# Head of a decoder trunk: every second chunk of the modulation matvec moved from VectorE to TensorE

## What was changed

A semaphore `head_mm` counts the chunks that TensorE has used. TensorE multiplies the odd chunks of each of the four head units by the column `cs[:, j]`, with the chunk's blocks of 128 columns as weights, and accumulates in the eight columns of PSUM bank 7; the reduction of the accumulator then adds to the same columns. VectorE does the even chunks and raises `ada_step` by two for each. SyncE waits for the engine that used the slot. `stt` is VectorE's multiply-and-add of two operands, `UCH` is 16 and `UG` is 8.

```diff
--- before.py
+++ after.py
@@ -197,6 +197,7 @@
         raw_free = sem("raw_free")
         xhi_ready, xlo_ready = sem("xhi_ready"), sem("xlo_ready")
 
+        head_mm = sem("head_mm")
         head_full = [sem(f"head_full{s}") for s in range(HEAD_SLOTS)]
         acc_zero, acc_bias = sem("acc_zero"), sem("acc_bias")
         ada_step = sem("ada_step")
@@ -314,6 +315,13 @@
             n = n % HEAD_SLOTS
             return ring[:, n, :] if n < RING else ada_w[:, n - RING, :]
 
+        def head_used(eng, n):
+
+            if n % 2:
+                eng.wait_ge(head_mm, n // 2 + 1)
+            else:
+                eng.wait_ge(ada_step, n + 2)
+
         block = ctx.enter_context(nc.Block())
 
         @block.sync
@@ -322,13 +330,13 @@
             sp.dma_start(cst[:, :], consts[:, :]).then_inc(cst_in, 16)
             for n in range(HEAD_UNITS * UCH):
                 if n >= HEAD_SLOTS:
-                    sp.wait_ge(ada_step, n - HEAD_SLOTS + 1)
+                    head_used(sp, n - HEAD_SLOTS)
                 sp.dma_start(head_slot(n), ada_d[n, :, :]).then_inc(head_full[n % HEAD_SLOTS], 16)
                 if n == 2 * HEAD_SLOTS:
                     sp.dma_start(xs[:, :, :], x.rearrange("b (t p) d -> p (b t) d", p=P)).then_inc(x_in, 16)
 
             for s in range(RING):
-                sp.wait_ge(ada_step, max(n for n in range(HEAD_UNITS * UCH) if n % HEAD_SLOTS == s) + 1)
+                head_used(sp, max(n for n in range(HEAD_UNITS * UCH) if n % HEAD_SLOTS == s))
                 sp.dma_start(ring[:, s, :], stream[s, :, :]).then_inc(ring_full[s], 16)
             with sp.Fori(1, DEPTH * CYCLES) as cyc:
                 for s in range(RING):
@@ -533,8 +541,22 @@
                     m.then_inc(w_used, 1)
 
             pe.wait_ge(cst_in, 16)
-            for u in range(4):
-                reduce_unit(u, u % 2, u)
+            pe.wait_ge(cs_ready, 1)
+            for u in range(HEAD_UNITS):
+                if u:
+                    pe.wait_ge(mod_ready, u)
+                for j in range(1, UCH, 2):
+                    n = u * UCH + j
+                    pe.wait_ge(head_full[n % HEAD_SLOTS], n // HEAD_SLOTS * 16 + 16)
+                    for k in range(UG):
+                        m = pe.matmul(ps[:, 7, k:k + 1], head_slot(n)[:, k * P:(k + 1) * P], cs[:, j:j + 1],
+                                      start=j == 1 and k == 0, stop=False)
+                    m.then_inc(head_mm, 1)
+                pe.wait_ge(ada_step, u * UCH + UCH)
+                for k in range(UG):
+                    m = pe.matmul(ps[:, 7, k:k + 1], ada_acc[:, u % 2, k * P:(k + 1) * P], ones[:, 0:1], start=False,
+                                  stop=k == UG - 1)
+                m.then_inc(ada_red, 1)
 
             with pe.Fori(0, DEPTH) as l:
                 norm_transposes(l, 0)
@@ -1137,7 +1159,7 @@
                 ada_finish(u, modf[:, at:at + UG])
 
             for u in range(HEAD_UNITS):
-                for j in range(UCH):
+                for j in range(0, UCH, 2):
                     n = u * UCH + j
                     if j == 0:
                         v.wait_ge(acc_bias, u * 16 + 16)
@@ -1145,7 +1167,7 @@
                         v.wait_ge(ada_step, n)
                     v.wait_ge(head_full[n % HEAD_SLOTS], n // HEAD_SLOTS * 16 + 16)
                     stt(ada_acc[:, u % 2, :], head_slot(n), cs[:, j:j + 1], ada_acc[:, u % 2, :], ALU.mult,
-                        ALU.add).then_inc(ada_step, 1)
+                        ALU.add).then_inc(ada_step, 2)
                     if u and j == UCH // 2:
                         head_finish(u - 1)
             head_finish(HEAD_UNITS - 1)
```

## The program it belongs to

```python
cs = jax.nn.silu(c)
for l in range(DEPTH):
    mod = (cs @ w_ada[l] + b_ada[l]).reshape(B, 6, D)
    sh1, sc1, gt1, sh2, sc2, gt2 = [mod[:, i][:, None, :] for i in range(6)]
    h = rmsnorm(x, g_pre_mix[l]) * (1.0 + sc1) + sh1
    ...
```

## Baseline

| What | Value |
|---|---|
| time, median of 3 runs | 3037.22 us (3037.01 to 3037.35) |
| profiled execution, its own time | 3035.42 us |
| span in the profile | 3033.7 us |
| TensorE matmul busy | 2553.3 us (84%) |
| VectorE busy | 2024.8 us (67%) |
| ScalarE busy | 1209.4 us (40%) |
| first chunk on VectorE starts | 13.37 us |
| last chunk on VectorE starts | 98.39 us |
| first projection matmul | 121.89 us |

### Profiler output for the unedited kernel

One profiled execution on the slowest core, in us unless ns is written; L12 is line 12 of the kernel. 1 busy time (PEld: TensorE's weight loads), 2 busy tenths in 40 slices (PEclk: granted clock), 3 DMA queues, 4 the chain that ended last, 5 costly groups with the idle time before them and its releaser, 6 DMA issues. The chain is left out here.

```text
span 3033.7 us, 48693 instructions
## 1 busy us (share of the span) xinstructions
PE 2553.3 (84%) x16960; PEld 2338.0 (77%) x16960; DVE 2024.8 (67%) x2240; ACT 1209.4 (40%) x1698; POOL 430.4 (14%) x506
## 2 busy tenths in 40 slices
PE   0599954769799999999959996466879999999997
PEld 0599933548799999988849995254669999998886
DVE  8786778449788886545557676965788755554554
ACT  1334331524444444444454343234344444443443
POOL 1011267002111110000001115630111000000000
PEclk9999965769799999999979997567879999999999
DMA  9797701009598886556528792110568755554563
GB/s 396 269 322 279 284 28 52 19 28 364 180 329 306 312 331 213 180 206 193 194 78 292 275 337 96 35 49 28 210 234 288 259 181 185 181 181 159 193 192 128
DMA packets 167008, 611.88 MB, mean 202 GB/s; under 512 B 19232, under 2 KB 19248, under 8 KB 165840
## 3 DMA queue, kind: packets, MB, share of 16 engines
q1 hardware_dynamic: 119360, 437.08, 41.0%
q0 software_dynamic: 47504, 172.90, 16.1%
HBM read 607.81 MB, written 2.10 MB: 201 GB/s over the span
## 5 line engine op out<-in xcount | busy, mean ns | idle before, releaser
L1083 DVE TENSOR_TENSOR w_lo<-ring,w_hi 128x1024 fp32r<-128x1024 f32 x744 | 903.2, 1227 | 716.8 <-ACT w_hi L816 716.3
L508 PE MATMUL ps<-hT_hi,w_hi 128*128 128x256 f32 x4064 | 1162.2, 286 | 49.4 <-DVE w_lo L1083 27.9
L816 ACT ACTIVATE w_hi<-ring 128x1024 fp32r<-128x1024 f32 x744 | 777.9, 1057 | 994.9 <-PE ps L508 576.1
L508 PE MATMUL ps<-hT_lo,w_hi 128*128 128x256 f32 x4064 | 1159.1, 285 | 0.0
L508 PE MATMUL ps<-hT_hi,w_lo 128*128 128x256 f32 x4064 | 1159.0, 285 | 0.0
L508 PEld LDWEIGHTS ps<-hT_hi,w_hi 128*128 128x128 f32 x4064 | 790.4, 194 | 50.9 <-issue 50.9
L508 PEld LDWEIGHTS ps<-hT_lo,w_hi 128*128 128x128 f32 x4064 | 790.3, 194 | 0.0
L508 PEld LDWEIGHTS ps<-hT_hi,w_lo 128*128 128x128 f32 x4064 | 789.6, 194 | 0.0
L1089 DVE SCALAR_TENSOR_TENSOR ada_acc<-ada_w,cs,ada_acc 128x1024 f32<-128x1024 f32 x348 | 454.3, 1306 | 8.2 <-DMA ada_w<-ada_d 0.5
L374 POOL DMA_DIRECT2D ada_w<-ada_d x320 | 172.1, 538 | 1380.4 <-DVE ada_acc L1089 1363.8
L531 PE MATMUL ps<-w_hi,x_hi 128*128 128x512 f32 x944 | 292.9, 392 | 18.4 <-DVE x_lo L1083 14.1
(11 more groups left out here) (221 smaller groups left out, 1982.6 us busy)
## 6 DMA issues: line engine op xcount, KB each, us to landing
ring<-stream SPq DMA_DIRECT2D x760, 512.0 KB, 4.3
ada_w<-ada_d POOLq DMA_DIRECT2D x320, 512.0 KB, 5.7
ring<-ada_d SPq DMA_DIRECT2D x36, 512.0 KB, 9.5
ada_w<-ada_d SPq DMA_DIRECT2D x28, 512.0 KB, 9.6
aux<-aux_d POOLq DMA_DIRECT2D x2, 1353.0 KB, 8.3
xs<-x SPq DMA_DIRECT2D x1, 2048.0 KB, 11.9
spare_lo<-glu_d POOLq DMA_DIRECT2D x2, 1024.0 KB, 5.2
out<-xs SPq DMA_DIRECT2D x2, 1024.0 KB, 3.9
```

The source lines that it names most:

```text
L508: m = pe.matmul(ps[:, bank, col:col + SEQ], w[:, s, ks], h[:, k, :], start=k == 0 and p == 0, stop=k == KT - 1 and p == 2)
L816: s.activation(w_hi[:, c % SPLIT, :], ring[:, c % RING, :], ACT.Copy).then_inc(hi_ready, 1)
L1083: return v.tensor_tensor(o, a, b, op)
```

## Forecast, written ahead of the run

TensorE at its slow clock was taken to bound the head: 7.7 us start, four units of 32 us and three waits of 2 us, about 142 us instead of 103.4 us; 38 us shaded to 36 gave 3073 us, range 3050 to 3083 us.

## Timing with the edit

Change in run time: +1.4%.

| | before | after |
|---|---|---|
| median of 4 runs, us | 3037.17 (3037.01 to 3037.35) | 3078.04 (3077.51 to 3079.61) |
| ratio after / before | | 1.0135, 95% interval 1.0118 to 1.0153 |
| span in the profile, us | 3033.7 | 3076.4 |
| VectorE busy, us | 2024.8 | 1984.3 |
| TensorE matmul busy, us | 2553.3 | 2660.9 |

The kernel is 40.9 us slower. The first projection matmul comes 40.8 us later, so nearly all of the loss is made in the head. Behind that matmul the spans differ by 1.9 us (2911.8 and 2913.7 us).

A forecast was written before the change was run, and what follows sets the result against it.

The forecast's parts named there:

- DMA and VectorE were level: Head: VectorE about 1.31 us a chunk, DMA 1.28 us, so a free TensorE could take away only the last microseconds.
- The slow clock: Head: one-column matmuls leave TensorE slow throughout, so eight chunks take 28.4 us and the reduction 3.55 us, about 32 us a unit.
- The start: Head: TensorE can start once cs is there, at 7.7 us.
- The borders: Between head units: units 1 to 3 each wait some 2 us for VectorE's ninth chunk to land and be used.
- The sum: Head: 7.7 + 4 x 32 + 3 x 2, last reduction ending at about 142 us instead of 103.4 us.
- The shading: Whole kernel: the 38 us of added time lowered to 36 us, giving 3073 us.
- The rival that was not slower: Head: fast clock, borders hidden by nine slots, DMA alone ends it at 103 us: 3036 us; faster 0.02, within 0.2% 0.05.
- the forecast's alternative of a fast clock: Head: chunk 1.84 us, under DMA's 2.56 us a pair; three borders and the tail lose about 4 us each: some 3053 us.

## Review

### Why the prediction was right

The forecast was 3073 us in a range of 3050 to 3083 us, slower with a chance of 0.93. Measured: 3078.04 us against 3037.17 us.

**Main cause.** TensorE takes 3.41 us for a chunk that VectorE takes 1.31 us for, and DMA brings two chunks in 2.56 us. TensorE's share therefore sets the head, whose last reduction ends at 143.8 us in place of 103.4 us; nothing later makes up for it. With seven eighths of TensorE's new products left out and everything else kept, the kernel took 3046.3 us, 31.8 us less. With the wait at the border between units taken away instead (two PSUM banks in turn), it took 3068.0 us, 10.0 us less. With both it took 3034.4 us, level with the kernel before. So some 32 to 34 us are TensorE's pace and some 10 to 12 us the late starts, depending on which of the two is taken away first.

**DMA and VectorE were level: right.** The forecast read a chunk as 1.31 us of VectorE and 1.28 us of DMA, and concluded that even a free TensorE would bring only microseconds. With one eighth of TensorE's products and two PSUM banks in turn, DMA moved about 409 GB/s until the last chunk, and the head ended 2 us earlier than before the change (101.4 against 103.4 us).

**The slow clock: right.** The forecast took 3.55 us for a chunk, the reduction's time in the head, and not the 1.84 us that it takes in the layer. Only the term's size was a little off: 3.55 us is the length of 16 records to the end of the last one, while the next group starts after 3.41 us. That made the sum 36 x 0.14 = 5 us too long. Four wide matmuls of 512 columns ahead of each chunk brought the chunk itself down to 1.70 us, which shows that the clock was the reason; one ahead of each chunk left it slow. The Trainium skill ("TensorE: Matmul & The Clock Gate", Part 1) says that the throttled state is the default and that activity releases it. The traces agree with the default state: the first chunk, at 10.7 us, was already at 3.41 us. Of the release they show that one-column float32 matmuls did not bring it here: with two PSUM banks in turn TensorE was busy with them for 123.08 of 123.30 us, and the last group still took 3.55 us. The forecast had argued this from the layer, where a reduction is followed by some 1 us without work and the clock then falls. That reading pointed the right way, but the row alone did not show it, since the gap might have been the reason. The run with four wide matmuls shows it without a gap: there the granted clock fell from 1.00 to 0.50 in the middle of a reduction.

**The start: mis-sized.** The forecast let TensorE begin at 7.7 us, when the silu of c is there. It began at 10.7 us, when the first of its chunks had landed.

**The borders: the wait was right, its size wrong for the first.** The forecast put 2 us on each of three borders between units, for VectorE's ninth chunk to land and be used. Its 4.3 us from issue to landing was a row of another stream, over the whole kernel; in the head of the changed kernel the chunks had medians of 4.2 and 4.4 us. Measured were 6.8, 1.3 and 1.4 us, 9.5 us in place of 6. Ahead of the first, VectorE stood still for 6.25 us for a chunk to land, where 1.3 us is usual: the 2 MB load of x had been issued at 28.4 us among the chunks, and 2 MB at 409 GB/s are 5.1 us. In the second and third unit nothing stands in between.

**The sum.** These errors nearly cancel: 5 us too much in the pace against 3 us (start) and 3.5 us (borders) too little. The forecast had the last reduction end at 142 us, and it ended at 143.8 us.

**The shading: wrong.** The forecast then took 2 us off the 38 us of its sum, without a row for it. The shift at the first projection was 40.8 us, and everything behind only moved along.

**The rival that was not slower** (fast clock, borders hidden by the nine slots, DMA alone setting the head, 3036 us): both conditions failed. With seven eighths of TensorE's products left out and the wait at the borders taken away, the kernel does behave so, at 3034.4 us.

**What my own expectations got wrong.** A border costs more than its 2 us when TensorE is not the bottleneck. With only the first of the eight blocks of each odd chunk multiplied by TensorE, I had expected at most 3042 us and measured 3046.3 us. With every fourth chunk on TensorE I had expected 3043 us and measured 3051.9 us, with the head ending at 118.9 us. TensorE holds slots until VectorE's copy behind the ninth chunk lets it start, loads are issued in order, and DMA runs dry (down to 0 GB/s for 2 us at a border with one block of eight, for 2.5 us with every fourth chunk). In the forecast's alternative of a fast clock (3053 us) the border was put at 4 us, which is nearer: with one block of eight, the head's last reduction ended at 112.3 us against 101.4 us with the wait taken away too, 3.6 us a border. No run had the whole of the work at the fast clock and nothing added, so the 3053 us stay untested.

### What to carry to other kernels

Before moving work from a busy engine to an idle one, look at who is level with the busy one: here DMA was, and the most that could be had was 2 us of 3037. Cost the work on the other engine by a row of the same shape in the same surroundings, since the same eight matmuls took 3.55 us in the head and 1.84 us in the layer. And when two engines consume one ring of slots in order, a wait of either holds up the loads of both.

### What the runs showed of the hardware

- One-column float32 matmuls, each with its own load of 128x128 weights, did not raise TensorE's clock in 123 us of work: with two PSUM banks in turn TensorE was busy for 123.08 of 123.30 us, and sixteen records took 3.54 us at its start and 3.55 us at its end. In the run with four added matmuls the granted clock fell from 1.00 to 0.50 while TensorE worked through such a group, 11 records in 0.93 us and then 6 in 1.00 us. With one matmul of 512 columns added per chunk the chunk still took its 3.3 to 3.4 us; with four it took 1.70 us from the first chunk on.
- The clock column can't be relied on until it has first moved: in the head of the changed kernel it said 1.00 while records came at half their later pace. Behind its first fall it went with the durations: with four added matmuls, those at 0.50 at the start of the third unit took 6.73 us and the later ones, at 1.00, 3.68 us. The Trainium skill ("TensorE: Matmul & The Clock Gate", Part 1) warns that clock events in the trace have been seen to be unreliable. The trace agrees for the head: 1.00 beside 3.41 us in the changed kernel and beside 1.70 us with four wide matmuls. The durations of like records are the better clock.
- A float32 matmul of 512 columns took 0.88 us at the fast clock. The Trainium skill ("FP8 and Floating Point Precision", TensorE Precision Notes) states four passes through the array for true float32. By it, 4 x 512 columns at 2.4 GHz are an estimate of 0.85 us. The trace agrees.
